# Delta rule, first batch: block inverses in four steps of 64x64 products, with GpSimd masks and adds and ScalarE evictions

**Trace summary.** How to read it: one execution, slowest core, us unless ns; L and a number is a source line. 1 busy time by engine, 2 the same in 40 slices (tenths; PEclk the granted TensorE clock), 3 DMA queues, 4 the chain that set the end, 5 groups by cost and what they waited for, 6 DMA issues and landing times.

```text
span 1341.0 us, 24387 instructions
## 1 busy us (share of the span) xinstructions
PE 1243.7 (93%) x9813; PEld 556.3 (41%) x9814; DVE 414.3 (31%) x930; ACT 255.2 (19%) x493; POOL 116.9 (9%) x194
## 2 busy tenths in 40 slices
PE   5999898697988999999999999999999999999885
PEld 2445354586654333433333334333333433343332
DVE  1255369877857112111111111112111111211113
ACT  2322442245141111111111112001100110010002
POOL 0311470157000000000000000000000000000000
PEclk8999899889987999999999999999999999999998
DMA  9959111010868999999999999999999999999994
GB/s 352 397 177 356 34 63 47 4 36 29 324 250 331 423 426 426 427 428 428 426 429 427 426 428 427 426 428 426 428 428 426 428 428 426 429 426 427 429 427 175
DMA packets 48277, 458.58 MB, mean 342 GB/s; under 512 B 4432, under 2 KB 4832, under 8 KB 22880
## 3 DMA queue, kind: packets, MB, share of 16 engines
q1 hardware_dynamic: 48224, 457.81, 82.4%
HBM read 456.15 MB, written 1.05 MB: 341 GB/s over the span
## 4 chain that ended last, share of the span: by engine, by line
PE 73%; DMA 18%; DVE 5%; ACT 2%; issue 2%; POOL 0%; SPq 0%; DVEq 0%; ACTq 0%; POOLq 0%
PE bank L1256 25%; DMA arena<-in_w_up 17%; PE bank L1284 14%; PE bank L744 8%; PE bank L1213 4%; PE bank L1204 3%; PE bank L655 2%; PE bank L1135 2%; PE bank L615 2%; PE bank L1265 1%; PE bank L916 1%; DVE arena L1839 1%; PE bank L1248 1%; DMA arena<-in_x 1%; PE bank L1277 1%
## 5 line engine op out<-in xcount | busy, mean ns | idle before, releaser
L1256 PE MATMUL bank<-arena 128*64 128x512 f32 x2176 | 480.8, 595 | 25.8 <-DMA arena<-in_w_up 14.5
L1256 PEld LDWEIGHTS bank<-arena 128*64 128x64 f32 x2176 | 151.5, 136 | 336.2 <-issue 279.2
L1284 PE MATMUL bank<-arena 128*64 128x512 f32 x1088 | 239.2, 592 | 0.0
L2409 DVE TENSOR_SCALAR arena<-bank 128x512 f32<-128x512 f32 x34 | 23.6, 693 | 381.4 <-PE bank L1256 381.4
L1284 PEld LDWEIGHTS bank<-arena 128*64 128x64 f32 x1088 | 76.0, 136 | 140.4 <-issue 137.9
L744 PE MATMUL bank<-arena 128*128 128x512 f32 (+1 forms) x320 | 123.1, 538 | 0.0
L744 PEld LDWEIGHTS bank<-arena 128*128 128x128 f32 x320 | 60.1, 193 | 58.1 <-issue 55.3
L2302 DVE TENSOR_SCALAR arena<-arena 96x64 bf16<-96x64 f32 x35 | 8.8, 251 | 234.9 <-PE bank L1284 234.9
L1213 PE MATMUL bank<-arena 64*128 64x512 f32 x280 | 69.6, 614 | 0.8 <-ACT arena L1654 0.8
L1204 PE MATMUL bank<-arena 128*128 128x64 bf16 x1680 | 62.6, 198 | 1.1 <-DVE arena L2298 1.1
L1204 PEld LDWEIGHTS bank<-arena 128*128 128x128 bf16 x1680 | 62.8, 117 | 1.2 <-DVE arena L2298 1.2
(11 more groups left out here) (379 smaller groups left out, 1028.5 us busy)
## 6 DMA issues: line engine op xcount, KB each, us to landing
arena<-in_w_gate SPq DMA_DIRECT2D x64, 2048.0 KB, 27.1
arena<-in_w_up SPq DMA_DIRECT2D x64, 2048.0 KB, 25.6
arena<-in_w_down SPq DMA_DIRECT2D x64, 2048.0 KB, 27.6
arena<-in_w_ada SPq DMA_DIRECT2D x12, 2048.0 KB, 9.5
arena<-in_wfm SPq DMA_DIRECT2D x20, 512.0 KB, 3.3
arena<-in_wz SPq DMA_DIRECT2D x4, 1024.0 KB, 14.1
arena<-in_w_out SPq DMA_DIRECT2D x2, 2048.0 KB, 8.5
arena<-in_x SPq DMA_DIRECT2D x2, 1024.0 KB, 7.7
```

Of the source, the lines that this page charges most:

```text
L1256: last = mm(ps[m][64 * c_:64 * c_ + 64, :], xcT[:, k, :], w[:, k % 4, 512 * c_:512 * c_ + 512], start=False, stop=(k == KT - 1))
L1284: last = mm(ps[2][64 * c_:64 * c_ + 64, :], hidT[:, k % 4, 64 * (k // 4):64 * (k // 4) + 64], w[:, k % 4, 512 * c_:512 * c_ + 512], start= ...
L2409: v.tensor_scalar(hid[0], ps[0][:, :], LIMIT, None, ALU.min).then_inc(*L.mark("a"))
```

**Old kernel.**

- median of 3 runs: 1353.95 us (1348.21 to 1356.31)
- the profiled execution's own time: 1342.85 us
- its span: 1341.0 us
- PE busy / DVE busy / ACT busy / POOL busy: 1243.7 / 414.3 / 255.2 / 116.9 us
- chain that ended last: PE 73%, DMA 18%, DVE 5%, ACT 2%
- HBM read: 456.15 MB

**Task.**

```python
strict = idx[:, None] > idx[None, :]
lmat = jnp.einsum('bhncd,bhnsd->bhncs', kb, k) * jnp.exp(jnp.where(strict, rel, -jnp.inf))
mmat = lmat + jnp.eye(CHUNK, dtype=lmat.dtype)
rhs = jnp.concatenate([v * beta[..., None], kb * jnp.exp(G)[..., None]], axis=-1)
sol = lax.linalg.triangular_solve(mmat, rhs, left_side=True, lower=True, unit_diagonal=True)
U, W = sol[..., :dv], sol[..., dv:]
```

**Patch.** Batch 0 is brought to the same form as batch 1: GpSimd zeroes the diagonal 16x16 blocks of its matrix in place (`masked`), VectorE spreads the block inverses to both triangular forms (`inv_t`, `inv0`), and four rounds of 64x64 products follow (`upward`): the masked matrix times `inv_t`, `inv0`, the sum so far, and the second product. ScalarE evicts each round, and GpSimd adds after the second and the fourth (`half`, `whole`). On TensorE batch 1's grams now come before and between the first products. `level` is gone from VectorE.

```diff
+        inv_t, inv, down, inv0, down0 = (view(area(n), 32, C) for n in ("inv_t", "inv", "down", "inv0", "down0"))
+        steps_of_up = (down0, inv_t, down, inv0)
...
+            def upward(n, g):
+                bank = ps[2 + GROUP_ORDER.index(g)]
+                if n == 0:
+                    pe.wait_ge(*L.at("pool", "masked", g))
+                    pe.wait_ge(*L.at("dve", "inv_t0", g))
+                    pe.wait_ge(*(L.at("dve", "MT", 3) if GROUP_ORDER.index(g) < 2 else L.at("dve", "rel", 7)))
+                elif n == 1:
+                    pe.wait_ge(*L.at("dve", "inv0", g))
+                    pe.wait_ge(*L.at("act", "up", 0, g))
+                elif n == 2:
+                    pe.wait_ge(*L.at("pool", "half", g))
+                else:
+                    pe.wait_ge(*L.at("act", "up", 2, g))
+                for u in range(8 * g, 8 * g + 8):
+                    for half in range(2):
+                        r = slice(64 * half, 64 * half + 64)
+                        last = mm(bank[r, 64 * (u % 8):64 * (u % 8) + 64], (down0[r, u, :] if n else MT[r, 0, u, :]),
+                                  (inv_t, inv0, inv_t, down)[n][r, u, :], start=True, stop=True)
+                last.then_inc(*L.mark("up", n, g))
...
             def solved(b):
                 if b == 0:
-                    pe.wait_ge(*L.at("act", "XTo", b))
                     pe.wait_ge(*L.at("dve", "MT", 7))
...
+                    if b == 0:
+                        for g in GROUP_ORDER[:2] if t == 0 else GROUP_ORDER[2:]:
+                            pe.wait_ge(*L.at("pool", "whole", g))
...
             for G in range(4, 8):
                 spread_decays(G)
-            level_p(0)
             pe.wait_ge(*L.at("pool", "kT", NKQ - 1))
             pe.wait_ge(*L.at("dve", "rel", 3))
             gram(2)
+            for g in GROUP_ORDER[:2]:
+                upward(0, g)
             gram(3)
-            pe.wait_ge(*L.at("dve", "rel", 7))
-            level_x(0)
-            last_product(0)
-            last_level(0)
+            for g in GROUP_ORDER[2:]:
+                upward(0, g)
+            for n in range(1, 4):
+                for g in GROUP_ORDER:
+                    upward(n, g)
+            pe.wait_ge(*L.at("dve", "MT", 7))
             ssd_gram()
             ssd_decay(0)
             solved(0)
...
+            def upward(n):
+                for g in GROUP_ORDER:
+                    act.wait_ge(*L.at("pe", "up", n, g))
+                    f(steps_of_up[n][:, 8 * g:8 * g + 8], view(ps[2 + GROUP_ORDER.index(g)][:, :], 8, C), ACT.Copy).then_inc(*L.mark("up", n, g))
...
             for G in range(4, 8):
                 decays(G)
-            inverses()
+            for n in range(4):
+                upward(n)
             solutions(0)
...
             def spread_inverses(b):
...
                 if b:
-                    dve.wait_ge(*L.at("pe", "QX", 0))
-                    dve.wait_ge(*L.at("pool", "blocks"))
...
+                    dve.wait_ge(*L.at("pool", "whole", GROUP_ORDER[3]))
+                else:
+                    dve.wait_ge(*L.at("pe", "fm", NFM - 1))
+                for dst, step in ((inv_t, "inv_t"), (inv, "inv")) if b else ((inv_t, "inv_t0"), (inv0, "inv0")):
+                    for g in GROUP_ORDER:
...
             for G in range(4, 8):
                 decay(G)
-            level(0)
             for G in range(4, 8):
                 couple(G)
...
+            pool.wait_ge(*L.at("dve", "packed", 0))
+            pool.wait_ge(*L.own())
+            for g in GROUP_ORDER:
+                e_ = MT[:, 0, 8 * g:8 * g + 8].rearrange("p u (b c) -> p u b c", b=4)
+                g_.tensor_tensor(e_, e_, off.unsqueeze(1).unsqueeze(3).broadcast_to([P, 8, 4, 16]), ALU.mult).then_inc(*L.mark("masked", g))
...
+            for g in GROUP_ORDER:
+                us = slice(8 * g, 8 * g + 8)
+                pool.wait_ge(*L.at("act", "up", 1, g))
+                g_.tensor_tensor(inv_t[:, us], inv_t[:, us], inv0[:, us], ALU.add).then_inc(*L.mark("half", g))
             for G in range(4):
                 keg(G)
             pool.wait_ge(*L.at("dve", "MT", 7))
-            g_.memset(area("XTf"), 0.0).then_inc(*L.mark("XTf"))
+            for g in GROUP_ORDER:
+                us = slice(8 * g, 8 * g + 8)
+                pool.wait_ge(*L.at("act", "up", 3, g))
+                pool.wait_ge(*L.own())
+                g_.tensor_tensor(XTf[:, us], inv_t[:, us], inv0[:, us], ALU.add).then_inc(*L.mark("whole", g))
```

More of the change, by code:

```diff
@@ L182, in lay_out_sbuf @@
     put(at["X0"][0], ("inv_t", 2048))
-    put(at["US"][0] + 2048, ("inv", 2048))
-    put(at["kdS"][0] + 2048, ("down", 2048))
+    put(at["US"][0], ("inv0", 2048), ("inv", 2048))
+    put(at["kdS"][0], ("down0", 2048), ("down", 2048))
     assert at["XT0"][0] == at["X0"][0] + 1024
@@ L333, in layer_program @@
         blocks, edge, off = view(area("blocks"), 2, 4, 16), view(area("edge"), 2, 16), area("off")
-        inv_t, inv, down = (view(area(n), 32, C) for n in ("inv_t", "inv", "down"))
+        inv_t, inv, down, inv0, down0 = (view(area(n), 32, C) for n in ("inv_t", "inv", "down", "inv0", "down0"))
+        steps_of_up = (down0, inv_t, down, inv0)
         kdS, US = view(area("kdS"), 8, 512), view(area("US"), 8, 512)
@@ L926, in solved @@
                     pe.wait_ge(*L.at("pool", "keG", 2 * t + 1))
-                    if b:
+                    if b == 0:
+                        for g in GROUP_ORDER[:2] if t == 0 else GROUP_ORDER[2:]:
+                            pe.wait_ge(*L.at("pool", "whole", g))
+                        pe.wait_ge(*L.at("act", "up", 3, GROUP_ORDER[1]))
+                    else:
                         for g in GROUP_ORDER[:2] if t == 2 else GROUP_ORDER[2:]:
@@ L940, in solved @@
                     last.then_inc(*L.mark("W", t))
+                    if t == 0:
+                        pe.wait_ge(*L.at("pool", "whole", GROUP_ORDER[3]))
                     for d in range(2):
@@ L1885, in pack_blocks @@
                     if g == 0:
-                        v.tensor_scalar(packed, src, of, None, ALU.mult).then_inc(*L.mark("first", b))
+                        v.tensor_scalar(packed, src, of, None, ALU.mult).then_inc(*L.mark())
                     else:
@@ L1949, in spread_inverses @@
                 v.transpose(src.rearrange("p u c -> p c u"), area("Ysym").rearrange("p (u c) -> p c u", c=16)).then_inc(*L.mark("turned", b))
-                dve.wait_ge(*L.at("pool", "masks"))
                 dve.wait_ge(*L.own())
+                dve.wait_ge(*L.at("pool", "blocks"))
                 if b:
-                    dve.wait_ge(*L.at("pe", "QX", 0))
-                    dve.wait_ge(*L.at("pool", "blocks"))
[L1955 to L1973, removed]
+                    dve.wait_ge(*L.at("pool", "whole", GROUP_ORDER[3]))
+                else:
+                    dve.wait_ge(*L.at("pe", "fm", NFM - 1))
+                for dst, step in ((inv_t, "inv_t"), (inv, "inv")) if b else ((inv_t, "inv_t0"), (inv0, "inv0")):
+                    for g in GROUP_ORDER:
+                        m_ = blocks[:, g // 2 if dst is inv_t else 1 - g // 2]
+                        v.tensor_tensor(dst[:, 8 * g:8 * g + 8].rearrange("p u (b c) -> p u b c", b=4),
+                                        src[:, 8 * g:8 * g + 8, :].unsqueeze(2).broadcast_to([P, 8, 4, 16]),
+                                        m_.unsqueeze(1).broadcast_to([P, 8, 4, 16]), ALU.mult).then_inc(*L.mark(step, g))
@@ L2578, in _ @@
             pool.wait_ge(*L.at("dve", "MT", 7))
-            pool.wait_ge(*L.at("dve", "first", 1))
-            pool.wait_ge(*L.own())
-            g_.memset(area("XTf"), 0.0).then_inc(*L.mark("XTf"))
+            for g in GROUP_ORDER:
[3 more added lines that the diff above has]
+                g_.tensor_tensor(XTf[:, us], inv_t[:, us], inv0[:, us], ALU.add).then_inc(*L.mark("whole", g))
             pool.wait_ge(*L.at("dve", "inv", GROUP_ORDER[3]))
```

**After the run.** Change in run time: +0.6%.

The changed kernel is slower: ratio 1.006 to the kernel before, 95% interval 1.0036 to 1.0084, or about 8 us. Medians of 20 runs each were 1354.17 and 1343.95 us.

A forecast was written before the change was run, and what follows sets the result against it. From about 430 us full DMA engines bound the kernel, waiting for expert weights. Block products ending near 293.5 instead of 298.75 us gave 1353.95 - 5 = 1349 us, range 1342 to 1356; within 1% had chance 0.91.

The forecast's parts named there:

- GpSimd adds of 1.1 us: In the first batch's new path, GpSimd's adds after the product rounds were put at 1.1 us.
- Its chain gains 1.3 us: VectorE's chain: barrier 2.9 us later, wait of 2.98 us and mask of 1.29 us removed, so 1.3 us gained.
- The barrier: The point behind the last convolution, before VectorE's decays; forecast to move by about 2.9 us.
- The doubled spread: VectorE spreads the first batch into eight pieces, not four: 4.91 for 2.50 us, starting about 0.5 us later.
- the wait for the first products and their mask: VectorE behind the barrier: a wait of 2.98 us and a mask of 1.29 us were to go.
- The solve: VectorE's solution of the second batch: no lengthening forecast, VectorE coming free at 278.5 us.
- The idle time ahead of the block products: VectorE's 3.54 us wait after the second batch's spread was to vanish, with four groups lying ready.
- The first batch's path: Four product rounds, evictions and GpSimd adds: products done at 262 us, last sum about 268, solutions evicted about 275.
- GpSimd's later work: GpSimd's work after the adds was to start 1.2 us earlier and take hardly any of the 5 us gain.
- One to one to the end: Expert-weight loads start when the delta stage frees their places, so its loss or gain reaches the end unchanged.
- The way to the slower side: Rounds don't overlap, sums come at 281 us and hold back the second batch's spread: 1361 us; no separate chance given.

**Why the prediction was wrong.**

**The main cause.** The change put GpSimd instructions that read SBUF over VectorE's own work on SBUF, and the two engines held each other up. The second batch's solve on VectorE, for which the rest of the delta stage waits, grew from 17.43 to 26.17 us. The kernel before with nothing added but twelve GpSimd adds over that solve took 26.76 us for it and was 0.48% slower (0.22 to 0.74%). The changed kernel with adds and masks taken from GpSimd and given to TensorE and ScalarE solved in 17.41 us (1.26 us of waiting apart) and was not told apart from the kernel before (ratio 1.0012, 0.9979 to 1.0045). The changed kernel itself has 1.006. The Trainium skill, page "SBUF — State Buffer", section "Who interferes with whom", has the rule, an exclusive lock on a shared pair of ports. The trace agrees in the times, with a four-element copy at 1.12 us instead of 0.17 us; the lock itself is in no trace here.

**What failed** was the step that costed GpSimd's new work by GpSimd's own time alone ("GpSimd adds of 1.1 us") and VectorE's chain by the rows of before ("Its chain gains 1.3 us"): the time that VectorE loses under GpSimd was put at nothing, and it was 10.8 us, 8.7 in the solve and 2.1 in a convolution. The sum by steps, counted from the first batch's pack:

- The barrier was to move by 2.9 us; it moved by 5.1. The doubled spread (4.91 for 2.50 us) and the wait for the last projection (0.64 us) came as forecast; the other 2.1 us are the convolution under the masks (1.28 + 4.49 us for 0.55 + 3.12).
- Behind the barrier VectorE was to save 4.3 us, the wait for the first products and their mask. It did: from its decays to the second pack 7.82 us instead of 12.09.
- The solve was taken as unchanged. It lost 8.7 us, the largest term of all.
- The idle time ahead of the block products was to vanish and groups were to lie ready. Both came so: VectorE went from the spread to the first three evictions without a gap, and from the spread's start to the last eviction it took 19.67 us instead of 23.95.
- In all 5.1 - 4.3 + 8.7 - 4.3 = 5.3 us lost (unrounded: 5.06 - 4.27 + 8.74 - 4.28 = 5.25), where 5 were to be gained.

That the idle time vanished is in part luck. The first batch's path was late as well: its last sum was forecast for 268 us and its solution for 275, and they ended at 275.4 and 282.6 us, some 5.4 us late with the 2.1 us between the profiles taken off; on it GpSimd's own twelve instructions took 3.1 us longer (16.3 us instead of 13.2). VectorE, to be free at 278.5 us, came later still, at 291.3. With the solve at its old length no run shows the idle time gone: with adds and masks on TensorE and ScalarE, where sums by products with the identity cost that path 9 us, VectorE waited 1.26 us ahead of the spread and 3.91 us behind it, and the last block product came 0.7 us later than before. So no run shows the 5 us of gain, with GpSimd's instructions or without.

**GpSimd's later work** was to start 1.2 us earlier and to cost hardly anything. It waits for the end of VectorE's second spread, which came 11.6 us later in the profile (291.33 for 279.71 us), 9.5 of them counted from the first batch's pack. The block products won back 4.3 us of that by overlap; GpSimd's queue did not, and the chain of waits ran through it behind the block products. It added nothing in the end: in the recurrence that follows, the delay was 5.0 us.

**One to one to the end**: a delay in the delta stage was to reach the end as it is. In the changed kernel that held roughly: 5.3 us at the last block product, 6.4 us at the first load of `w_out`, 8.0 us at the end of the profiled span, 8 us in the ratio of the runs. The step to 6.4 us is TensorE's clock, granted at 0.50 from 328 to 330 us, where two groups of products took 3.2 us instead of 1.9. What makes the last 1.6 us was not followed; the interval of the time, 5 to 11 us, holds all of these. As a rule it fails: in the profile with the adds alone on TensorE 2.6 us at the last block product became 9.2 at the first load, and in that of the kernel before with twelve adds 6.1 became 14.0, both with the clock at 0.50 from 325 to 340 us. So part of the runs' times comes from the clock, how much isn't known, and the lengths of the stages carry the argument.

**The way to the slower side** that the prediction named, sums that come too late for the second spread, did not happen: the last sum ended at 275.4 us, 11 us before VectorE wanted it. The loss named for it, 7 us, was near the measured 8; its reason was not.

**The range.** The measured median, 1354.17 us, lies inside the 1342 to 1356 us that were predicted, and the change stayed within 1%. The first is luck: the range was built on a median of three runs, 1353.95 us, and over 20 runs the kernel before took 1343.95 us, so that 5 us less would have been 1339 us.

**What to carry to other kernels.**

An idle engine is not free if its instructions hold up those of the busy one: before work is put on GpSimd, look at what VectorE runs at that moment. Here GpSimd cost nothing under VectorE instructions that read PSUM (0.42 us with it, 0.41 without), under reductions (0.19 us) and transposes (1.07 us); under a chain of small instructions from SBUF to SBUF each could cost VectorE nearly a whole GpSimd instruction (0.17 us became 1.12 us, under instructions of 1.1 us). Moving four of the twelve GpSimd instructions to the stretch just before, where VectorE reads PSUM, took 1.8 of 5.3 us off the delay of the last block product.

**What the runs showed of the hardware that was not expected.**

- The wait goes by the length of GpSimd's instruction (1.1 us alone), not VectorE's: a copy of four elements a partition went from 0.17 to 1.12 us, a product of 64 elements from 0.26 to 1.12 us, three multiply-adds of 512 from 2.33 to 4.76 us. Not every one waits: a product of 16 elements between two that did kept its 0.18 us. GpSimd pays too: 1.43 us for an add (17.18 us for twelve), where it took 1.1 us alone.
- It depends on the operands: products with one operand in PSUM (0.42 us), reductions (0.19 us) and the transpose (1.07 us) kept their times under GpSimd, and a GpSimd clearing, which only writes, left the multiply-adds at 2.33 us.
- A sum laid into PSUM by a product with the identity cost TensorE 1.1 us for a 128x512 group (9.0 us for eight).
- TensorE's clock fell in some profiles in the recurrence behind the delta stage and not in others. The changed kernel had TensorE busy for 16.72 us of the 20 from 300 us on, and a granted clock of 0.89 from 325 to 340 us; the kernel before with twelve GpSimd adds had 16.60 busy us and then 0.50, which is 1.2 GHz; the kernel with adds and masks on TensorE and ScalarE had 13.54 busy us and then 1.00. With nearly the same busy time the clock fell for a short and for a long stretch, and why stays open.
